# First norm of a decoder trunk: another order of loads, casts and root table, and sixteen products without a use

**Trace summary.** The page is one execution under the profiler, slowest core; times in us unless marked ns, Lnnn a source line. Parts: engine busy times, 40 slices in busy tenths (PEclk is TensorE's granted clock), DMA queues, the critical chain, the costliest instruction groups (busy, mean ns, idle before and its releaser), DMA issues.

```text
span 551.3 us, 9983 instructions; the slowest of 8 cores (545.4 to 551.3 us)
## 1 busy us (share of the span) xinstructions
PE 501.0 (91%) x4220; PEld 479.4 (87%) x4220; DVE 316.4 (57%) x549; ACT 174.9 (32%) x293; POOL 112.1 (20%) x108
## 2 busy tenths in 40 slices
PE   0399999999999999998957989899999999999996
PEld 0299999999999999998945778899989979999985
DVE  3854783564265655677978454279941433336892
ACT  4545624342542433442002242111123020014470
POOL 1733131311221312217984002000000000000000
PEclk9999999999999999998967795589999999999998
DMA  8905434636445445353200064300059988797750
GB/s 251 311 3 138 131 115 114 187 88 185 115 117 145 115 103 155 117 148 111 66 7 20 23 199 137 131 23 2 1 169 332 344 323 281 262 308 262 290 217 19
DMA packets 32160, 83.60 MB, mean 152 GB/s; under 512 B 12067, under 2 KB 12067, under 8 KB 32117
## 3 DMA queue, kind: packets, MB, share of 16 engines
q1 hardware_dynamic: 26072, 80.55, 46.2%
q10 hardware_dynamic: 5693, 1.15, 1.2%
q0 software_dynamic: 352, 1.28, 0.8%
HBM read 81.62 MB, written 1.36 MB: 150 GB/s over the span
## 4 chain that ended last, share of the span: by engine, by line
PE 75%; DVE 16%; DMA 3%; ACT 3%; issue 2%; ACTq 0%; SPq 0%; DVEq 0%; POOLq 0%
PE ps L629 20%; PE ps L1045 13%; PE ps L681 8%; PE ps L982 7%; DVE tanh_out L480 3%; DVE conv_out L484 2%; PE ps L913 2%; PE ps L1068 2%; PE ps L1070 2%; PE ps L937 2%; PE ps L886 2%; PE ps L895 2%; PE ps L639 2%; PE ps L948 2%; PE ps L924 2%
## 5 line engine op out<-in xcount | busy, mean ns | idle before, releaser
L588 POOL TENSOR_TENSOR w_lo<-ring,w_hi 128x1024 fp32r<-128x1024 f32 x24 | 58.1, 2420 | 149.5 <-ACT w_hi L1093 149.3
L629 PE MATMUL ps<-h_hi,w_hi 128*128 128x268 f32 (+1 forms) x384 | 83.7, 300 | 1.4 <-POOL w_lo L588 1.4
L629 PE MATMUL ps<-h_hi,w_lo 128*128 128x268 f32 (+1 forms) x384 | 79.8, 290 | 0.0
L629 PE MATMUL ps<-h_lo,w_hi 128*128 128x268 f32 (+1 forms) x384 | 79.7, 289 | 0.0
L681 PE MATMUL ps<-h_own,ring 128*128 128x66 f32 (+1 forms) x576 | 68.1, 272 | 0.0
L681 PEld LDWEIGHTS ps<-h_own,ring 128*128 128x128 f32 x576 | 67.4, 192 | 0.0
L629 PEld LDWEIGHTS ps<-h_hi,w_hi 128*128 128x128 f32 x384 | 61.8, 193 | 2.3 <-POOL w_lo L588 1.5
L629 PEld LDWEIGHTS ps<-h_lo,w_hi 128*128 128x128 f32 x384 | 61.1, 192 | 0.0
L629 PEld LDWEIGHTS ps<-h_hi,w_lo 128*128 128x128 f32 x384 | 61.1, 193 | 0.0
L1531 DVE SCALAR_TENSOR_TENSOR conv_out<-ps,prm,conv_out 128x528 f32<-128x528 f32 x48 | 36.6, 763 | 19.1 <-ACT conv_out L1153 18.0
L1045 PE MATMUL ps<-h_n,late 128*128 128x96 f32 x256 | 28.9, 275 | 0.0
(11 more groups left out here) (294 smaller groups left out, 957.5 us busy)
## 6 DMA issues: line engine op xcount, KB each, us to landing
ring<-in_w_units SPq DMA_DIRECT2D x86, 512.0 KB, 5.4
late<-in_w_units SPq DMA_DIRECT2D x8, 2048.0 KB, 9.6
m_mem<-in_w_units SPq DMA_DIRECT2D x4, 2048.0 KB, 9.1
v_mem<-in_w_units SPq DMA_DIRECT2D x4, 1536.0 KB, 8.8
x_in<-in_x_t SPq DMA_DIRECT2D x4, 528.0 KB, 7.5
x_t_blocks<-tri_solved SPq DMA_DIRECT2D x6, 96.0 KB, 3.5
sel_raw<-in_selects POOLq DMA_DIRECT2D x1, 512.0 KB, 11.1
small_raw<-in_w_small SPq DMA_DIRECT2D x1, 384.0 KB, 11.8
```

The costliest lines, as they stand in the source:

```text
L588: nc.gpsimd.tensor_tensor(w_lo[:, u % 2, :], ring[:, slot, :], w_hi[:, u % 2, :].bitcast(F32), ALU.subtract).then_inc(sem("w_lo"), 1)
L629: mm = nc.tensor.matmul(out[:, half, :], a(s, k), x[:, k, HALO - halo + half * HL:HALO + (half + 1) * HL], start=start and n == 0, stop=st ...
```

**Starting point.**

- time, median of 3 runs: 550.35 us (550.12 to 552.51)
- profiled execution: 553.13 us, span of its slowest core 551.3 us
- TensorE busy: 501.0 us, 91% of the span
- VectorE, ScalarE, GpSimd busy: 316.4, 174.9, 112.1 us
- chain that ended last, by engine: PE 75%, DVE 16%, DMA 3%, ACT 3%
- GpSimd issues the load that waits for the last quarter of x: at 12.44 us
- ScalarE loads the root's table: from 15.30 us, 1.28 us
- TensorE ends the first unit of weights: at 39.98 us

**Task.**

```python
def rmsnorm(x, g):
    xf = x.astype(jnp.float32)
    y = xf * lax.rsqrt(jnp.mean(xf * xf, axis=-1, keepdims=True) + EPS)
    return (y * g.astype(jnp.float32)).astype(x.dtype)

h_res = jnp.concatenate([meta, x], axis=1)      # 528 x 1024
h = rmsnorm(h_res, norm1_g[l])
proj = h @ w_in[l]                              # keys, values, queries, gates
...                                             # attention, gated delta rule, merge
h = rmsnorm(h_res, norm2_g[l])
up = causal_dwconv(h @ w_up[l], ffn_conv_w[l])
u_gate, u_val = jnp.split(up, 2, axis=-1)
h_res = h_res + (jax.nn.silu(u_gate) * u_val) @ w_down[l]
```

**Patch.** ScalarE calls the root once on a single column at the start; its squares no longer wait for the parameters, and the roots do; the cast of the first weight unit comes before the roots, that of the second behind them. GpSimd zeroes its four buffers before it waits for x and issues two loads. TensorE, after the sums of squares, waits for the first cast and does 16 products of 128 by 512 whose result nothing reads.

```diff
+WARM = 16
 @block.gpsimd
     pool.dma_start(prm[:], params).then_inc(sem("params_loaded"), 16)
-    pool.wait_ge(sem(f"x_loaded{X_PARTS - 1}"), 16)
-    pool.dma_start(cst[:], consts).then_inc(sem("const_loaded"), 16)
-    pool.dma_start(sel_raw[:], selects).then_inc(sem("selects_loaded"), 16)
     nc.gpsimd.memset(v_tok[64:TP, :, :], 0.0).then_inc(sem("pool_start"), 1)
     pool.wait_ge(sem("pool_start"), 1)
     for rows in (n_hl, g_hl, b_hl):
         nc.gpsimd.memset(rows[2 * R_GRP:P, :].bitcast(F32), 0.0).then_inc(sem("pool_start"), 1)
     pool.wait_ge(sem("pool_start"), 4)
+    pool.wait_ge(sem(f"x_loaded{X_PARTS - 1}"), 16)
+    pool.dma_start(cst[:], consts).then_inc(sem("const_loaded"), 16)
+    pool.dma_start(sel_raw[:], selects).then_inc(sem("selects_loaded"), 16)
 # TensorE, first()
         nc.tensor.matmul(pair(0)[:, half, :], ones[:], root1[:, half * HL:(half + 1) * HL],
                          start=True, stop=True).then_inc(sem("n1_sum"), 1)
+
+    pe.wait_ge(sem("w_hi"), 1)
+    for _ in range(WARM):
+        nc.tensor.matmul(ps[:, 4, :], w_hi[:, 0, 0:P], w_hi[:, 0, 0:512], start=True, stop=True)
 # ScalarE, first()
-    act.wait_ge(sem("params_loaded"), 16)
+    act.wait_ge(sem("ones"), 1)
+    nc.scalar.activation(root1[:, 0:1], ones[:, 0:1], ACT.Sqrt)
     for k in range(KD):
         ...
         nc.scalar.activation(sq[:, k % 2, :], x_in[:, k, :], ACT.Square).then_inc(sem("n1_sq"), 1)
     act.wait_ge(sem("small_loaded"), 16)
     nc.scalar.copy(small_hi[:], small_raw[:]).then_inc(sem("small_hi"), 1)
+    split(0)
+    act.wait_ge(sem("params_loaded"), 16)
     for half in range(2):
         act.wait_ge(sem("n1_sum"), half + 1)
         nc.scalar.activation(root1[:, half * HL:(half + 1) * HL], pair(0)[:, half, :], ACT.Sqrt,
                              bias=param("eps"), scale=1.0 / D).then_inc(sem("n1_rooted"), 1)
-    for u in range(2):
-        split(u)
+    split(1)
```

**Estimate beforehand.** The last low part, at about 34.7, plus 1.8 us of products would end the first unit at 36.5 against 39.98; behind it almost only TensorE counts. The 3.5 us, all on the path, gave 547.0 us, range 545.3 to 550.1.

**Outcome.** The kernel needs nearly the same time, 0.28% less.

The changed kernel took 550.88 us (median of 23 executions) against 552.72 us for the kernel before, timed beside it: a ratio of 0.9972, 95% interval 0.996 to 0.9985. It is faster by about 0.3%: 1.5 us by the ratio, 1.84 us by the medians. Three executions of the changed kernel and one of the kernel before ran in a slower state, with the cores of one die at a lower clock (568 us and more); the ratio and all means over executions leave them out, the medians do not. The predicted 547.0 us was subtracted from the earlier 550.35 us, a low median of three.

A forecast was written before the change was run, and what follows sets the result against it.

The forecast's parts named there:

- 2.3 us to the reordering: First unit: the first and last low parts of h would be ready about 2.3 us earlier.
- 1.2 us to the idle products: TensorE's start: idle products from about 16.5 to 23.3 us would put its slow stretch into idle time; 3.5 less 2.3.
- a microsecond saved before the first unit's products reaches the end: Behind the first unit's products the chain is almost only TensorE, which waits little, so savings should arrive whole.
- the reciprocals would start 1.0 us earlier: Roots: squares start with x and gain under 1 us, table loads early, first cast eats part; reciprocals near 16.1.
- the way to a slowdown: First weights land so late that their cast holds the roots until about 18.5: some 553.2 us; slower 0.06.
- h would be freed of GpSimd's subtractions: Normalised input: subtractions start some 3 and about 2 us earlier, only one h product slowed: 1.3 us more.
- all of it is on the path: End of the first unit: 36.5 against 39.98 us before, the sum of 3.5 us all reaching the kernel's time.

**Why the prediction was too high.**

The change makes the kernel faster by 0.28% (0.15% to 0.4%), and the reordering on ScalarE and GpSimd does it, not the idle products (the 16 of TensorE whose result nothing reads). Without the idle products the changed kernel was as fast (ratio to before 0.9973 against 0.9972); the idle products alone, in the kernel before, gave nothing (1.0008, 0.999 to 1.0026). The predicted gain of 3.35 us was about twice the measured one: 1.84 us by the medians, 1.5 us by the ratio. The prediction gave 2.3 us to the reordering, which measured 2.1, and 1.2 us to the idle products, which measured 0.5 us at the end of the first unit of weights and nothing at the end of the kernel: this is the step that failed first of all. The predicted 547.0 us missed by 3.9 us; 2.4 us of that is its base, 550.35 us, a median of three executions, where 23 gave 552.72.

Point by point (the end of the first unit is read from ScalarE's first convolution step, as a mean over the eight cores in one or two profiled executions; "spans" are means over the cores and many executions):

- That a microsecond saved before the first unit's products reaches the end: right. The reordering without idle products ended the first unit 2.12 us earlier, and the cores' spans were 2.08 us shorter.
- That the reciprocals would start 1.0 us earlier: wrong, it was 0.3 us (17.52 to 17.19, mean over the cores). The squares did gain what was forecast (the sums over partitions began 0.96 us earlier, at 14.67), but the cast put before the roots waits for the first weights, which land at 15.1 to 16.4 on the different cores. With the cast put back behind the roots the reciprocals started at 16.45. The prediction took the cast's own microsecond from its rows, and named the late landing only as the way to a slowdown.
- That h would be freed of GpSimd's subtractions: right, and larger than forecast. The subtractions started 2.6 us earlier (19.34 to 16.73), and the first two h products took 1.94 us instead of 3.92, 2.0 us less, where 1.3 us less had been forecast. One product was still slowed, as forecast, but the prediction gave it half of the two products' 3.87 us, and the traces show no even share: in the kernel before the first took 1.15 us and the second 2.85 (means over the cores), and the second ended 0.56 to 0.57 us behind GpSimd's second subtraction on every core, as if held until it was done. In the changed kernel GpSimd's second subtraction ends before the second product starts, so only the first one's small share is left: 1.26 us and 0.76. The first low part of h came 2.06 us earlier, against 2.3 predicted, the last one 2.13. That this sum came out so near is luck: 0.7 us too much for the roots and 0.7 us too little for h cancelled. The cast ahead of the roots, although it delays them, is worth 1.1 us of the first unit: with it put back the first two products of h took 3.98 us and the unit ended at 38.28 instead of 37.19 (mean of two profiled executions). The Trainium skill, SBUF — State Buffer, section "Who interferes with whom", states that a VectorE instruction with two inputs in SBUF contends with a GpSimd instruction that reads SBUF, and that one with at most one such input, outside VectorE's two-port modes, does not. The traces agree: h, with two such inputs, stretched; the two reciprocals, with one, took 3.46 us beside GpSimd's subtraction and 3.47 where GpSimd was idle for the first half of them.
- That the idle products would add 1.2 us (3.5 less 2.3): mis-sized, and this is the step that cost the most. They moved the first unit's end by 0.5 us in both kernels. The size was read from one core. On the profiled core of before, the slowest, TensorE ended the unit 3.05 us after the last low part of h, and this was one of the two cores whose slow stretch lasted longest (the time from the first real product until two products took 0.41 us in place of 0.65: 5.8 us there, 4.0 to 5.9 us on the eight). In the mean over the eight cores the unit ended 2.54 us after the last low part (37.46 to 40.00), and 1.92 us is needed in any case (35.33 to 37.25 with idle products). So at most 0.6 us stood to be won: behind its slow stretch TensorE outran the low parts of h and had nearly caught up.
- That all of it is on the path: shown for the reordering, not for the idle products. With them the first unit gained 2.7 us, and the cores' spans 2.1 us. In the profiled executions their half microsecond still stood at 302 us of the kernel (VectorE's instructions were 0.52 us ahead of the kernel before with idle products alone, 2.5 and 2.7 us with the whole change, 2.2 us without idle products). Between 302 and 327 us the spread of the cores grew, in every kernel, from under 1 us to between 2 and 3.7 us (standard deviation in one execution), and behind that single executions cannot follow half a microsecond. Over many executions time at the lower of TensorE's two levels was longer with idle products: 57.1 us per core, 55.7 without; alone in the kernel before, 57.4 against 56.3. But with the cast put back it was 56.2 with idle products, and each of these is uncertain by 0.2 to 0.5 us, so this link is not shown. Holding the products back with 43 idle ones until the unit ended as late as before (40.35 us) made the kernel slower than before by 0.35%, where the first unit alone would give 0.1%; what the idle products do to the later stages stays open.

Of the other parts, the early squares, early table and early zeroing are together worth about 1.1 us of the first unit: it ended at 39.35 us with idle products alone, at 38.28 with all but the early cast. No run takes them apart, but the traces of these two kernels do for the first two: the sums over partitions began 1.00 us earlier (15.62 to 14.62, mean over the cores) and the reciprocals 1.04 us, so nearly all of it is the squares'; the table's load had run beside the sums. By these rows the early zeroing was needed for the early cast to count: in the kernel before GpSimd's zeroing ended at 17.8 to 18.9 us on the eight cores, later than its subtraction starts in the changed kernel. Zeroing without the early cast, or the cast without it, was not run.

**What to carry to other kernels.**

Where two engines slow each other, order the work of the one by when the other needs its stretch free: a cast that delayed the roots paid for itself, since it moved GpSimd's subtraction under reciprocals that it does not disturb. Warming TensorE with idle products is worth at most what lies between its end without them and the moment that its last input allows; read that gap on all cores, not on the slowest, and look for it again at the end of the kernel. And take the base of a prediction from more than three executions when the effect is half a per cent.

**What the runs showed of the hardware.**

- The same program has cores from 539.2 to 546.9 us in one execution, and the granted clock goes with it (0.959 and 0.946). Over all executions and kernels here a fit gives 0.43 us of span for each microsecond more at half clock. The slowest core, which is the time, lay 3.6 us above the mean of the cores both before and after.
- The slow stretch at TensorE's start is not of one length, even in one execution. With an idle engine before them, the eight cores of the kernel before left it 4.0 to 5.9 us after their first real product in one execution, and 2.7 to 6.2 us in another. The profile's granted clock does not show it: it lists 1.00 from 25 to 31 us on the profiled core of before, where two products took 0.65 to 0.73 us against 0.41 later.
- Two products of VectorE beside two subtractions of GpSimd were not slowed alike: in the kernel before, and with the first cast put back behind the roots, the second product of h ended 0.56 to 0.57 us behind GpSimd's second subtraction on all eight cores (2.85 and 2.89 us long, against 0.76 with GpSimd idle).
- A clock of 0.81, neither of the two levels, was granted in the last stage of one profiled execution (533 to 547 us), and 1.00 in the same stage of the changed kernel's. The two profiled spans differ by 4.4 us, the times by 1.84 us, so two single profiles are unfit for a comparison at this size.
